# A decoder block with gathered experts: twelve ring rows, keys in one tile, a row order that counts TensorE's work

## The edit

The ring gets a twelfth row. Its 4 KB per partition come from the keys: the key matrix was held in two tiles, each with one key head repeated in both halves of the partitions; now one tile holds head 0 in the lower and head 1 in the upper 64 partitions, and the queries are reordered so that head h meets its key head's half. The projections then rotate 20 heads in place of 22 (12 in place of 14 in the first two blocks) and transpose one tile less. The first 48 u rows use six ring rows in place of four. `plan` gets TensorE's own work for each part (a fourth number in `sections`), and weighs the u rows of a part by the time VectorE has free against the time TensorE has free. In `room`, an increment of a semaphore after GpSimd's wait goes away, so that the wait stands directly ahead of the gather.

```diff
-RING = 11
+RING = 12
-FIRST_ROW, FEW_ROWS = 7, 4
+FIRST_ROW, FEW_ROWS = 6, 6
 ...
-    return ((8, 9, 9), (28, 11, 26), (38, index, 1.2 * index), (116, select, select),
-            (144, 8 * (wide + 0.2) + 2, 8 + 6 * nb), (162, 9, 56), (207, 58, 58))
+    return ((8, 9, 9, 0), (28, 11, 26, 14), (38, index, 1.2 * index, 2.4 * nb if nb > SHORT else 0),
+            (116, select, select, 0), (144, 8 * (wide + 0.2) + 2, 10 + 7 * nb, 7 + 7 * nb), (162, 9, 56, 40),
+            (207, 58, 58, 0))
 ...
-    room = [max(w - 1.02 * d, 0.02 * w) for w, (_, d, _) in zip(walls, parts)]
+    room_u = [max(w - 1.02 * d, 0.02 * w) for w, (_, d, _, _) in zip(walls, parts)]
+    room_v = [max(w - p, 0.02 * w) for w, (_, _, _, p) in zip(walls, parts)]
+    low, high = 1e-3, 1e3
+    for _ in range(60):
+        k = (low * high) ** 0.5
+        room = [w * u / max(u + k * v, 1e-9) for w, u, v in zip(walls, room_u, room_v)]
+        low, high = (k, high) if sum(room) * total / span > rows_u else (low, k)
 ...
-        KV = sb("KV", 4 * SEQ)
-        k0T, k1T, kiT = (KV[:, i * SEQ:(i + 1) * SEQ] for i in range(3))
+        KV = sb("KV", 3 * SEQ)
+        kT, kiT = KV[:, 0:SEQ], KV[:, SEQ:2 * SEQ]
 ...
                         vused.wait(pool, b, n // 2 + 1)
-                    pool.sem_inc(s_room, 1)
 ...
-                sc.copy(raw[:, 0:512], bank(2))
+                sc.copy(raw[:, 0:512].rearrange("p (i a d) -> p a i d", a=2, d=HD),
+                        bank(2).rearrange("p (a i d) -> p a i d", a=2, d=HD))
 ...
-                    half = slice(h % 2 * HD, h % 2 * HD + HD)
-                    kT = (k0T, k1T)[h // 4]
+                    half = slice(h // 4 * HD, h // 4 * HD + HD)
                     for part in wide_steps:
-                        last = te.matmul(SB[:, part], qT[half, h // 2, :], kT[half, part], start=True, stop=True)
+                        last = te.matmul(SB[:, part], qT[half, h % 4, :], kT[half, part], start=True, stop=True)
 ...
-                heads = 14 if few_keys(b) else 22
+                heads = 12 if few_keys(b) else 20
```

More of the change, by code:

```diff
@@ L79, in plan @@
     span = total * ROW_US
-    parts = sections(nb) or ((207, 0.0, span),)
+    parts = sections(nb) or ((207, 0.0, span, 0.0),)
     low, high = 0.0, 50.0
@@ L83, in plan @@
         k = (low + high) / 2
-        low, high = (k, high) if sum(max(w, k * d) for _, d, w in parts) < span else (low, k)
-    walls = [max(w, low * d) for _, d, w in parts]
+        low, high = (k, high) if sum(max(w, k * d) for _, d, w, _ in parts) < span else (low, k)
+    walls = [max(w, low * d) for _, d, w, _ in parts]
     walls = [w * span / sum(walls) for w in walls]
-    room = [max(w - 1.02 * d, 0.02 * w) for w, (_, d, _) in zip(walls, parts)]
+    room_u = [max(w - 1.02 * d, 0.02 * w) for w, (_, d, _, _) in zip(walls, parts)]
[5 more added lines that the diff above has]
+        low, high = (k, high) if sum(room) * total / span > rows_u else (low, k)
     steps, nu, nv = [], 0, 0
@@ L90, in plan @@
     carried_left = carried
-    for (end, _, _), wall, free in zip(parts, walls, room):
+    for (end, _, _, _), wall, free in zip(parts, walls, room):
         base_u, base_all = want_u, want_all
@@ L286, in hybrid_block @@
         P2 = sb("P2", D)
-        KV = sb("KV", 4 * SEQ)
-        k0T, k1T, kiT = (KV[:, i * SEQ:(i + 1) * SEQ] for i in range(3))
-        vv = grid(KV[:, 3 * SEQ:4 * SEQ], NB)
+        KV = sb("KV", 3 * SEQ)
+        kT, kiT = KV[:, 0:SEQ], KV[:, SEQ:2 * SEQ]
+        vv = grid(KV[:, 2 * SEQ:3 * SEQ], NB)
         keysT = grid(sb("keysT", HEADS * P), HEADS)
@@ L337, in hybrid_block @@
         late_acc = [B2, h2c, B2, h2c]
-        keys_raw = grid(KV[:, 3072:4096], HEADS)
+        keys_raw = grid(KV[:, 2048:3072], HEADS)
         cosT, sinT = diags[:, 0:256], diags[:, 256:512]
@@ L344, in hybrid_block @@
         stag = ring[:, D:D + 2560]
-        raw = ring[:, 3584:4992]
-        rot = ring[:, 4992:6400]
+        raw = ring[:, 3584:4864]
+        rot = ring[:, 4864:6144]
         rtmp = mix[:, 0:704]
-        kv4 = grid(KV, 4)
-        eqT = grid(kv4[:, 0, 512:1024], 4)
-        ezs, eat, essd = (kv4[:, i, 512:1024] for i in (1, 2, 3))
+        kv3 = grid(KV, 3)
+        eqT = grid(kv3[:, 0, 512:1024], 4)
+        ezs = kv3[:, 1, 512:1024]
+        eat, essd = ring[:, 11264:11776], ring[:, 11776:12288]
         eSC, exdt, exw = P2, P2[:, 0:512], P2[:, 512:1024]
@@ L357, in hybrid_block @@
         extok, esmall = ring[:, 10496:11008], ring[:, 11008:11056]
-        emixT, eotmp = kv4[:, 0:2, 512:1024], kv4[:, 2:4, 512:1024]
+        emixT, eotmp = kv3[:, 0:2, 512:1024], grid(ring[:, 11264:12288], 2)
         wbuf = [ring[:, 8448 + i * D:8448 + (i + 1) * D] for i in range(2)]
@@ L910, in project @@
                 a_proj.wait(act, b, 2)
-                sc.copy(raw[:, 0:512], bank(2))
+                sc.copy(raw[:, 0:512].rearrange("p (i a d) -> p a i d", a=2, d=HD),
+                        bank(2).rearrange("p (a i d) -> p a i d", a=2, d=HD))
                 weave.upto(10 * b + 1)
                 a_proj.wait(act, b, 3)
-                kk = bank(3)[:, 0:128].rearrange("p (g d) -> p g d", g=2)
-                for twice in range(2):
-                    sc.copy(raw[:, 512:768].rearrange("p (g t d) -> p g t d", g=2, t=2)[:, :, twice, :], kk)
+                sc.copy(raw[:, 512:640], bank(3)[:, 0:128])
                 if not few_keys(b):
-                    sc.copy(raw[:, 896:1152], bank(3)[:, 256:512])
+                    sc.copy(raw[:, 768:1024], bank(3)[:, 256:512])
                 sc.copy(vv[:, b, :], bank(3)[:, 128:256])
@@ L922, in project @@
                 if not few_keys(b):
-                    sc.copy(raw[:, 1152:1408], bank(4)[:, 0:256])
+                    sc.copy(raw[:, 1024:1280], bank(4)[:, 0:256])
                 for twice in range(2):
-                    sc.copy(raw[:, 768 + 64 * twice:832 + 64 * twice], bank(4)[:, 256:320])
+                    sc.copy(raw[:, 640 + 64 * twice:704 + 64 * twice], bank(4)[:, 256:320])
                 sc.copy(grid(dtwi, NB)[:, b, :], bank(4)[:, 320:336]).then_inc(a_raw.sem, 1)
@@ L939, in project @@
                     sc.copy(stag[:, 512:1024], bank(3))
-                for i, kT in enumerate((k0T, k1T, kiT)):
-                    last = sc.copy(grid(kT, NB)[:, b, :], bank(4)[:, i * P:(i + 1) * P])
+                for i, keys in enumerate((kT, kiT)):
+                    last = sc.copy(grid(keys, NB)[:, b, :], bank(4)[:, i * P:(i + 1) * P])
                 last.then_inc(a_rot.sem, 1)
@@ L1125, in early @@
                 for h in range(HEADS):
-                    half = slice(h % 2 * HD, h % 2 * HD + HD)
-                    at = h % 2 * 4 + h // 2
-                    last = te.matmul(pair[:, at * P:(at + 1) * P], eqT[half, h // 2, :], (k0T, k1T)[h // 4][half, 0:P],
+                    half = slice(h // 4 * HD, h // 4 * HD + HD)
+                    last = te.matmul(pair[:, h * P:(h + 1) * P], eqT[half, h % 4, :], kT[half, 0:P],
                                      start=True, stop=True)
@@ L1154, in early @@
                 for h in range(HEADS):
-                    at = h % 2 * 4 + h // 2
-                    last = te.matmul(pair[:, at * HD:(at + 1) * HD], grid(ePT, HEADS)[:, at, :],
+                    last = te.matmul(pair[:, h * HD:(h + 1) * HD], grid(ePT, HEADS)[:, h, :],
                                      vv[:, 0, h // 4 * HD:(h // 4 + 1) * HD], start=True, stop=True)
@@ L1262, in project @@
                 if not few_keys(b):
-                    turn(bank(3), rot[:, 896:1408], 4)
-                turn(bank(4), rot[:, 512:896], 3).then_inc(a_rps.sem, 1)
+                    turn(bank(3), rot[:, 768:1280], 4)
+                turn(bank(4), rot[:, 512:768], 2).then_inc(a_rps.sem, 1)
             pe.wait_ge(s_mod, 1)
@@ L1740, in early @@
                 vec.wait_ge(e_av, 1)
[L1741 to L1745, removed]
+                ve.tensor_tensor(grid(eat, HEADS), grid(pair[:, 0:512], HEADS), over_last(rsums, HD), ALU.mult)\
+                    .then_inc(e_attn, 1)
                 add_late(2, 3, 4)
```

## What the kernel has to compute

```python
def block(xb):                                  # 128 tokens
    q = (xb @ w_q).reshape(128, 8, 2, 64)
    s = jnp.einsum('thid,hikd->thik', q, sub_keys)
    sv, si = lax.top_k(s, 16)
    ...                                         # sums of both halves, top 16 of 256
    g = jax.nn.softmax(fv, axis=-1)
    u_sel = jnp.take(u, eidx, axis=0)           # 128 x 8 x 16 rows of 1024 f32
    act = jax.nn.gelu(jnp.einsum('thkd,td->thk', u_sel, xb)) * g
    v_sel = jnp.take(v, eidx, axis=0)
    return jnp.einsum('thk,thkd->td', act, v_sel)
```

## Baseline

| what | value |
|---|---|
| median of three runs | 3677.67 us |
| the profiled execution, its time and its span | 3694.42 us, 3692.7 us |
| TensorE busy | 2463.4 us (67%) |
| VectorE busy | 2453.6 us (66%) |
| GpSimd busy | 2368.6 us (64%) |
| ScalarE busy | 762.5 us (21%) |
| DMA | 1163.60 MB, 315 GB/s over the span |
| granted TensorE clock, mean | 0.791 |
| chain that ended last, by engine | PE 31%, DMA 18%, DVE 17%, issue 17%, POOL 13% |

### One profiled run, no edit

How to read it: one execution, slowest core, us unless ns; L and a number is a source line. 1 busy time by engine, 2 the same in 40 slices (tenths; PEclk the granted TensorE clock), 3 DMA queues, 4 the chain that set the end, 5 groups by cost and what they waited for, 6 DMA issues and landing times.

```text
span 3692.7 us, 39821 instructions
## 1 busy us (share of the span) xinstructions
PE 2463.4 (67%) x13292; PEld 1110.6 (30%) x13292; DVE 2453.6 (66%) x5312; ACT 762.5 (21%) x1916; POOL 2368.6 (64%) x2146
## 2 busy tenths in 40 slices
PE   7889936756575658655865677566866677655556
PEld 4665622312141214221431224121432134311111
DVE  2632655677667796779577876879587876744441
ACT  1211102212221212122221222121211222111111
POOL 1000146777777777777677766777587766777775
PEclk9999966887687877778776777887687866877788
DMA  7432288898989998999899988999799996999998
GB/s 269 155 130 75 79 318 331 308 368 324 347 297 368 354 383 320 345 362 376 291 335 345 346 329 287 352 341 354 263 331 348 354 336 237 351 362 408 382 408 334
DMA packets 328279, 1163.60 MB, mean 315 GB/s; under 512 B 38021, under 2 KB 46213, under 8 KB 326153
## 3 DMA queue, kind: packets, MB, share of 16 engines
q0 software_dynamic: 299008, 1088.06, 79.7%
q1 hardware_dynamic: 29066, 72.98, 5.5%
HBM read 1147.54 MB, written 13.37 MB: 314 GB/s over the span
## 4 chain that ended last, share of the span: by engine, by line
PE 31%; DMA 18%; DVE 17%; issue 17%; POOL 13%; ACT 4%; POOLq 0%; ACTq 0%; DVEq 0%
POOL ring L777 13%; DMA ring<-in_peer_v,idxv 11%; PE ps L1420 10%; DMA ring<-in_peer_u,idxu 6%; DVE ring L1687 6%; PE ps L1240 4%; PE ps L1355 3%; PE ps L1382 3%; PE ps L1341 3%; PE ps L1079 2%; DVE W L1885 2%; DVE mx L1882 2%; PE ps L1249 1%; PE ps L1394 1%; ACT W L999 1%
## 5 line engine op out<-in xcount | busy, mean ns | idle before, releaser
L1420 PE MATMUL ps<-ring,diags 64*64 64x512 f32 x8192 | 1375.5, 804 | 991.7 <-DMA ring<-in_peer_v,idxv 807.0
L1687 DVE CUSTOM_DVE_ANT_0 ring<-ring,HX 128x1024 f32<-128x1024 f32 x1024 | 1238.3, 1222 | 568.4 <-DMA ring<-in_peer_u,idxu 561.3
L777 POOL DMA_INDIRECT ring<-in_peer_u,idxu x1024 | 1166.7, 1139 | 482.1 <-issue 284.4
L777 POOL DMA_INDIRECT ring<-in_peer_v,idxv x1024 | 1163.1, 1136 | 380.5 <-issue 277.6
L1420 PEld LDWEIGHTS ps<-ring,diags 64*64 64x64 f32 x8192 | 369.1, 168 | 1917.1 <-issue 1525.4
L1059 ACT ACTIVATE diags<-ident,wgt 128x64 f32<-128x64 f32 x1024 | 283.3, 338 | 752.0 <-PE ps L1420 744.2
L1240 PE MATMUL ps<-W,ring 128*128 128x512 f32 (+4 forms) x640 | 211.5, 485 | 10.1 <-ACT ring L843 9.9
L1882 DVE MAX8 mx<-W 128x8 f32<-128x384 f32 (+5 forms) x192 | 171.2, 892 | 2.9
L1885 DVE MATCH_REPLACE8 W<-mx,W 128x384 f32<-128x384 f32 (+5 forms) x192 | 168.1, 875 | 0.0
L738 POOL DMA_DIRECT2D HX<-in_x x7 | 3.7, 532 | 249.1 <-DVE HX L1555 249.1
L1901 DVE CUSTOM_DVE_ANT_0 W<-ps,W 128x256 f32<-128x256 f32 (+6 forms) x56 | 46.1, 824 | 166.4 <-PE ps L1341 166.0
(11 more groups left out here) (380 smaller groups left out, 2210.0 us busy)
## 6 DMA issues: line engine op xcount, KB each, us to landing
ring<-in_w_ada SPq DMA_DIRECT2D x32, 512.0 KB, 4.3
ring<-in_peer_u,idxu POOLq DMA_INDIRECT x1024
ring<-in_peer_v,idxv POOLq DMA_INDIRECT x1024
spill<-ring SPq DMA_DIRECT2D x7, 1280.0 KB, 4.5
ring<-in_w_ada SPq DMA_DIRECT2D x8, 1024.0 KB, 5.4
W<-spill SPq DMA_DIRECT2D x14, 512.0 KB, 5.3
W<-in_w_in SPq DMA_DIRECT2D x3, 2048.0 KB, 14.6
HX<-in_x POOLq DMA_DIRECT2D x9, 512.0 KB, 4.6
```

The costliest lines, as they stand in the source:

```text
L777: pool.indirect_dma_start(out=buf, out_offset=None, in_=table[0], in_offset=bass.IndirectOffsetOnAxis(ap=index[:, n:n + 1], axis=0)).then_ ...
L1420: last = te.matmul(dst[outs, cols], diag[(n + m) % GR][half, :], bufs[m][half, cols], start=(n == 0), stop=(n == SLOTS - 2))
L1687: ve.tensor_tensor_reduce(buf, buf, h2c, 1.0, 0.0, ALU.mult, ALU.add, dots[:, n:n + 1]).then_inc(dot.sem, 1)
```

## Timing with the edit

Run time went down by 3.0%.

The kernel takes 3575.25 us (median of four, 3570.11 to 3584.88) where the kernel before took 3677.16 us beside it: a ratio of 0.9704, 95% interval 0.9677 to 0.9732, or 3677 x 0.0296 = 109 us less by the ratio and 102 us by the medians. The profiled executions differ by 3692.7 - 3577.5 = 115.2 us in their spans.

What follows compares the result with a forecast made beforehand. The prediction took the 16 DMA engines to bound the kernel from about 575 us, though not fully. Gains of 55 (stream), 3 (increment), 11 (start) and 1 (head) sum to 70 us: 3677.67 - 70 = about 3608 us, range 3550 to 3668.

Steps and rivals of the forecast that it cites:

- Bound by DMA, short of its limit: Stream from about 575 us: 16 DMA engines bind, busy 0.91 to 0.95; only their idle, some 220 of 2800 us, is winnable.
- What ends the idle time: Stream: a twelfth row gives each stop about 1.4 us of grace; short stops behind TensorE vanish, long ones stay, shortened.
- Where the order gets it: Stream: fewer v pairs where TensorE has its own products, which works on the long stops; no size of its own.
- The size of the stream's gain: Stream: a quarter of the 220 us of DMA idle time is won, 55 us, for ring row and order together.
- The start: First u rows, 522 to 552 us: six ring rows turn 2.7 us per row into 1.8, about 11 us over 12 rows.
- One head fewer in the projections: Projections: one fewer head adds perhaps 1 us of gain.
- The increment before the gather: GpSimd's gathers: taking the increment out of the wait can shorten the 0.30 us between them; counted as 3 us.
- The other side: Stream: new order bunches rows elsewhere, TensorE or VectorE starves later, about 3700 us; chance 0.07 of slower by over 0.5%.

## Looking back

### Why the prediction was right in its direction and range, and wrong in its cause

**Bound by DMA, short of its limit: right.** The forecast was that the 16 DMA engines set the pace from 575 us on and that only their idle time can be won. Between 650 and 1050 us their busy share rose from 0.91 to 0.95, the bytes stayed at 1163 MB, and the time fell from 3677 to 3575 us (ratio 0.9704, 95% interval 0.9677 to 0.9732); 3608 us had been forecast, 3550 to 3668. In the traces 83 us of the gain are DMA idle time that went away while the stream ran beside a mixer (237 us before, 154 after). That the time fell into the range is in part luck: the range was wide enough for a main term of 55 us that measured 88 to 98.

**What ends the idle time: wrong.** (Ratios are to the kernel before; a difference of 0.001 is 3.7 us.) The forecast put the twelfth ring row first, because one row time of 1.4 us is more than the mean stop of 1.2 us behind TensorE (209.4 us in 168 stops), and left the order the long stops. With the new order kept and eleven rows in the stream, the kernel took 3593.69 us (ratio 0.9756): the row is worth 19 us, give or take 12, and the stops behind TensorE are 77.6 us without it and 77.4 with it. With twelve rows kept and the old order, it took 3652.66 us (0.9918): **the new order is the main cause, 79 us (give or take 15) of about 109.** The mean hid where the stopped time was: 23 of the 168 stops lasted over 3 us, up to 13.3, and made up 142 of the 209 us. Nor did the row do what was forecast to the stops: with the old order they were 193.1 us in 135 stops with eleven rows and 178.9 us in 126 with twelve, the longest 12.7 and 12.4 us, so the short ones stayed and the long ones were hardly shortened.

**Where the order gets it.** The forecast had fewer v pairs where TensorE has its own products, which was right in kind; but it saw TensorE behind in the products of the output and the query, and 18 of the 23 stops over 3 us were beside attention. Nearly half of the idle DMA time, 107 of 237 us, lay in one part of each block's mixer, attention, in 413 of 2680 us. While TensorE does its scores, transposes and values, it has little time for v pairs, and their ring rows stay held: 22 of GpSimd's 168 stops behind TensorE fell there and took 120.7 of the 209.4 us. In one such part of the kernel before, TensorE was busy 67.5 of 79.1 us at a granted clock of 0.58 (1.0 is 2.4 GHz, half of it 1.2 GHz), so near the lower level, and DMA 0.73 of the time. The new order sends nine more u rows and two fewer v rows there, since VectorE was busy for only 40.1 us of it; the part then carries 42 rows in 71.3 us in place of 35 in 79.1, DMA busy 0.83. Over the seven blocks the attention parts take 22 us less with 31 rows more (61 more u rows, 30 fewer v rows), their stops behind TensorE are 4 of 15.8 us, and DMA idles in them for 49 us. That this is the order's doing shows in the kernel with twelve rows and the old order: 19 such stops of 115.4 us, and DMA idle for 108 us in the attention parts and 105 us elsewhere, against 49 and 105 with the new order. TensorE's clock is not what made these parts faster: its mean over the seven was 0.65 before, 0.65 with twelve rows and the old order, and 0.56 after.

**The two halves of the order.** With only the longer wall for the attention part the kernel took 3621.49 us (0.9836), with only the new sharing of u and v 3616.93 us (0.9841). Against 0.9918 with neither, each gives some 30 us with an uncertainty of about 25, and both together 79; whether one is worth more beside the other stays open. The sharing works by the kind of row: it leaves 14 v rows beside attention in place of 56. The longer wall gives those parts more rows.

**The size of the stream's gain: too small.** A quarter of 220 us of idle DMA time, 55 us, was a share without a row behind it; the order and the ring together were worth 79 + 19 = 98 us by the single runs, 88 us when both were undone at once (3666.66 us, 0.9942).

**The start: right in size as far as the noise allows, wrong in mechanism.** The forecast was that six early rows in place of four turn a cycle of 2.7 us per row into 1.8, worth 11 us. With four rows put back the kernel took 3585.64 us (0.9750), 10 us more by the medians, 17 by the ratios, and 3 when each median is divided by that of the kernel before beside it; the intervals of the ratios overlap. But the cycle of 2.7 us is still in the trace with six rows. It was read as a round trip through the ring; in fact DMA is full in it, 410 GB/s in both kernels, shared between the rows and two weight loads of 4 MB. What six rows do is further ahead: VectorE takes dot products between the steps of the last projections and waited for rows there; its waits for rows from 441 us to the end of that stretch were 21.7 us with four rows put back and 10.6 us with six, DMA was 0.83 and 0.91 busy, and the last projection's store came at 508.2 and 498.0 us (512.3 in the kernel before).

**One head fewer in the projections: not settled.** It was to give 1 us. With four early rows put back the first v gather came at 551.5 us, 8.4 us earlier than in the kernel before, and no single edit was run that says to what that is due. At the end of the kernel some 4 us are left for it and the increment together (next paragraph).

**The increment before the gather: no gain to be seen.** It was to shorten the 0.30 us between gathers, worth 3 us. The spacing is 0.30 us in both kernels. It was not put back alone. With the old order and eleven rows the kernel took 0.9942 of the kernel before, so the rest of the change is worth 21 us; with 17 of them the six early rows' by the ratios, 4 us are left, within the noise, and more only if the early rows are worth less.

**The other side** (the new order starves an engine elsewhere, 3700 us) did not come: the stops behind VectorE went from 82.1 to 87.7 us only, though in the attention parts they rose from 24.0 to 44.7 us.

The Trainium skill, page "Perfetto Trace Analysis", section "What 'DMA-bound' means", names what a DMA-bound kernel is bound on: specific DMA engines, the DMA sequencer, whose track is then solid with DMA work, or, as unlikely, the reading of SBUF. In these traces, for the block whose queries see 896 keys, the DMA engines bind in the top-256 search (0.99 busy after) and not in the attention part (0.73 before), where TensorE held the ring: the kernel is bound by two things in turn.

### What to carry to other kernels

When a stream of transfers runs beside work with several phases, read the DMA share by phase and not over the kernel: here 0.91 to 0.95 in windows of 400 us hid a phase at 0.73, and filling that phase with rows for the engine that was free there paid about four times what one more buffer did (79 and 19 us). Judge a deeper buffer by the distribution of the stops and not by their mean. And a schedule worked out from one engine's free time should count every engine that has to release a buffer.

### What the runs showed of the hardware that had not been expected

The rate that a full DMA share stands for isn't constant. In the kernel after, the top-256 search of one block ran at 376 GB/s with a share of 0.99, and the last stretch, with no mixer beside it, at 405 GB/s (the beginning, with the weight loads, at 410):

```profile
3150.00:3550.00 400.00, 237.93 (x1464) 65.57 (x1468) 157.81 (x260) 57.77 (x197) 305.33 (x311) 0.80 1.02 405
```

So "share" alone overstates how near the limit a stretch is; both numbers are wanted. What lowers the rate beside the mixer was not tested. The Trainium skill, page "DMA: Bandwidth & Descriptors", section "Measured (HBM→SBUF, 128 partitions, SWDGE, issued from GpSimd)", has 341 GB/s for a transfer of 1 MB and 425 for 16 MB. The 405 GB/s here, from many gathers of 512 KB with several in flight, lie between the two, closer to the large one.

The mean granted clock of TensorE rose from 0.791 to 0.811, and the mean of a v matmul fell from 804 to 750 ns. In the expert choice of the block whose queries see 896 keys it went from 0.83 to 0.93, in its attention part from 0.58 to 0.59, and over all seven attention parts it fell from 0.65 to 0.56. The gain in those parts is thus not the clock's. The kernel before, in timings with a mean clock of 0.806, still took 3668 and 3677 us, where the changed kernel took 3585 us at 0.808. Whether the clock gave a part of the gain elsewhere or followed from it was not separated.
